# Quarters instead of halves for the Q projection, a halved last norm, and other places for the splits and the adaLN sums

**Trace summary.** The page is one execution under the profiler, slowest core; times in us unless marked ns, Lnnn a source line. Parts: engine busy times, 40 slices in busy tenths (PEclk is TensorE's granted clock), DMA queues, the critical chain, the costliest instruction groups (busy, mean ns, idle before and its releaser), DMA issues.

```text
span 1215.0 us, 23283 instructions
## 1 busy us (share of the span) xinstructions
PE 1016.9 (84%) x9242; PEld 430.4 (35%) x9242; DVE 273.2 (22%) x691; ACT 250.7 (21%) x489; POOL 67.5 (6%) x96
## 2 busy tenths in 40 slices
PE   6999998989966699999868866888997789877775
PEld 3877654544311144434212312222332124211111
DVE  1478465252100011112101100111111011100002
ACT  2531255222211022222211211111221112111111
POOL 0112036310000000000000000000000000000000
PEclk9999999989977899999978977888999889877767
DMA  9996773789999955999999999999999999999995
GB/s 342 398 377 221 169 297 116 281 322 421 421 421 420 420 239 233 422 421 421 421 420 421 421 422 421 422 420 421 421 421 420 421 421 392 421 420 422 421 420 216
DMA packets 75918, 454.61 MB, mean 374 GB/s; under 512 B 8996, under 2 KB 11044, under 8 KB 26600
## 3 DMA queue, kind: packets, MB, share of 16 engines
q1 hardware_dynamic: 70680, 435.11, 88.1%
q0 software_dynamic: 5168, 18.48, 4.2%
HBM read 452.51 MB, written 1.05 MB: 373 GB/s over the span
## 4 chain that ended last, share of the span: by engine, by line
DMA 57%; PE 33%; DVE 3%; SPq 2%; ACT 2%; issue 1%; POOL 1%; DVEq 0%; ACTq 0%; POOLq 0%
DMA warena<-in_w_gu 22%; PE psum L860 13%; DMA parena<-in_w_down 9%; DMA parena<-in_w_gu 8%; DMA work<-in_w_down 7%; DMA warena<-in_w_down 7%; PE psum L893 6%; PE psum L665 3%; DMA h<-in_w_ada 2%; PE psum L808 1%; DMA warena<-in_w_qkv 1%; PE psum L794 1%; PE psum L637 1%; PE psum L682 1%; PE psum L753 1%
## 5 line engine op out<-in xcount | busy, mean ns | idle before, releaser
L860 PE MATMUL psum<-warena,work 128*32 128x512 f32 x1776 | 260.1, 703 | 70.2 <-DMA warena<-in_w_gu 70.2
L860 PE MATMUL psum<-parena,work 128*32 128x512 f32 x984 | 143.4, 692 | 34.5 <-DMA parena<-in_w_gu 34.5
L1424 DVE TENSOR_SCALAR work<-psum 128x256 f32<-128x256 f32 x47 | 20.0, 425 | 659.2 <-PE psum L860 659.2
L860 PEld LDWEIGHTS psum<-warena,work 128*32 128x32 f32 x1776 | 53.3, 118 | 247.8 <-DMA warena<-in_w_gu 150.6
L893 PE MATMUL psum<-warena,work 128*32 128x256 f32 x1600 | 102.1, 383 | 23.8 <-DMA warena<-in_w_down 16.7
L1106 ACT ACTIVATE work<-work 128x256 f32<-128x256 f32 x47 | 19.6, 416 | 496.4 <-DVE work L1424 496.4
L893 PE MATMUL psum<-parena,work 128*32 128x256 f32 x1008 | 67.3, 397 | 15.0 <-DMA parena<-in_w_down 10.8
L860 PEld LDWEIGHTS psum<-parena,work 128*32 128x32 f32 x984 | 29.1, 116 | 134.9 <-DMA parena<-in_w_gu 78.6
L893 PEld LDWEIGHTS psum<-warena,work 128*32 128x32 f32 x1600 | 44.5, 109 | 66.5 <-DMA warena<-in_w_down 25.2
L808 PE MATMUL psum<-work 32*128 32x256 f32 x768 | 62.3, 444 | 0.6 <-ACT work L1115 0.6
L1106 ACT ACT_TABLE_LOAD x47 | 60.3, 1283 | 1.4 <-issue 0.5
(11 more groups left out here) (215 smaller groups left out, 1058.2 us busy)
## 6 DMA issues: line engine op xcount, KB each, us to landing
warena<-in_w_gu SPq DMA_DIRECT2D x144, 1024.0 KB, 26.7
parena<-in_w_gu SPq DMA_DIRECT2D x89, 1024.0 KB, 26.5
warena<-in_w_down SPq DMA_DIRECT2D x76, 1024.0 KB, 25.9
parena<-in_w_down SPq DMA_DIRECT2D x39, 1024.0 KB, 26.9
work<-in_w_gu SPq DMA_DIRECT2D x23, 1024.0 KB, 26.9
work<-in_w_down SPq DMA_DIRECT2D x13, 1024.0 KB, 26.8
warena<-in_w_ada SPq DMA_DIRECT2D x16, 512.0 KB, 12.0
warena<-in_w_qkv SPq DMA_DIRECT2D x4, 2048.0 KB, 32.2
```

Of the source, the lines that this page charges most:

```text
L860: mm = pe.matmul(gate_up[part_rows(q)], xgT[:, k % PC, k // PC, :], gate_and_up(unit[k], q), start=False, stop=(k == KC - 1))
L1424: dve.tensor_scalar(gate_sb, psum[:, GATE_UP, 0:PW], LIMIT, None, ALU.min).then_inc(swiglu, 1)
```

**Timings so far.**

| | before |
|---|---|
| time, median of 3 (lowest to highest) | 1215.38 us (1215.27 to 1216.29) |
| the profiled execution's own time | 1216.81 us |
| its span in the trace | 1215.0 us |
| PE busy | 1016.9 us (84%) |
| DVE busy | 273.2 us (22%) |
| ACT busy | 250.7 us (21%) |
| HBM read | 452.51 MB, 373 GB/s over the span |
| chain that ended last | DMA 57%, PE 33%, DVE 3%, SPq 2%, ACT 2%, issue 1%, POOL 1% |

**Computes.**

```python
sh1, sc1, g1, sh2, sc2, g2 = jnp.split((silu_c @ w_ada[i] + b_ada[i])[:, None, :], 6, axis=-1)
csh1, csc1, ... = jnp.split(silu_cc @ w_ada[i] + b_ada[i], 6)
hc = modulate(rms_norm(ctx, norm_g[i, 0]), csh1, csc1)
h = modulate(rms_norm(x, norm_g[i, 0]), sh1, sc1)
q, k, v = [split_heads(t) for t in jnp.split(h @ w, 3, axis=-1)]
kc, vc = [split_heads(t) for t in jnp.split(hc @ w[:, D_MODEL:], 2, axis=-1)]
y = neighbourhood_attention(q, k, v, kc, vc, rpb[j]) @ w_o[j]
x = x + g1 * rms_norm(y, norm_g[i, 1])
x = x + g2 * rms_norm(moe(modulate(rms_norm(x, norm_g[i, 2]), sh2, sc2), *moe_w), norm_g[i, 3])
```

**Patch.**

- The adaLN weights of shift and scale come in four quarters of four loads each, repacked on the host so that a load is contiguous; the computation of `a1`, the modulation of `hT` and the order of Q's matmuls follow the quarters. K's four weight blocks wait for one quarter each.
- K's first block goes to PSUM banks that Q does not hold, and it waits for `hT_hi_ready` in place of `proj_sb`.
- Splits of the weights and low parts of the tokens sit at other places among the ring's steps, and the four sums come after steps 3, 6, 9 and 12 in place of 2, 5, 8 and 11. The ring starts, as before, once all tokens are normalised (`xn_ready`).
- The Sqrt table is loaded right behind the first Sigmoid. Ten more `zero_bank` matmuls run at the start.
- The wait for `b_down`'s rows moves behind expert 0's gate-and-up matmuls. In the last expert four small matmuls follow each of six k-steps; their result is not used.
- The last norm works in halves of 512 columns: VectorE multiplies by `g2` while ScalarE takes the squares of another half, and each half is stored by itself.

```diff
-            for h in range(2):
-                for k in range(KC):
-                    sp.dma_start(ada_slot[h][k], w_ada0[:, k, :, h * BANK:(h + 1) * BANK]).then_inc(ada_in[h][k], 16)
-                if h == 1:
+            for h in range(QUARTERS):
+                for i in range(KC // 2):
+                    sp.dma_start(ada_pair[h][i], w_ada_first[h, i]).then_inc(ada_in[h][i], 16)
+                if h == QUARTERS - 1:
                     sp.dma_start(ctx_sb[:], ctx[0].rearrange("(t p) n -> p t n", p=P)).then_inc(ctx_in, 16)
-                for k in range(4 * h, 4 * h + 4):
+                for k in range(2 * h, 2 * h + 2):
                     sp.dma_start(wq_sb[:, k, :], wq[:, k, 0:D]).then_inc(wq_in[k], 16)
...
             for b in range(4):
-                sp.wait_ge(ada_used, KC * (1 + b // 2))
+                sp.wait_ge(ada_used, KC * (b + 1))
                 sp.dma_start(kv_blk[b], wq[:, :, D + b * BANK:D + (b + 1) * BANK]).then_inc(kv_in[b], 16)
...
-        SUM_AFTER = (2, 5, 8, 11)
-        SPLITS_AT = {(0, 4): (1,), (0, 6): (2,), (0, 7): (3,), (1, 2): (4,), (1, 5): (5,), (1, 7): (6,),
-                     (2, 2): (7,), (2, 5): (8,), (2, 7): (9,), (3, 1): (10,), (3, 3): (11,), (3, 6): (12,)}
+        SUM_AFTER = (3, 6, 9, 12)
+        SPLITS_AT = {(0, 0): (1,), (0, 2): (2,), (0, 4): (3,), (0, 7): (4,), (1, 0): (5,), (1, 2): (6,), (1, 5): (7,),
+                     (2, 0): (8,), (2, 3): (9,), (2, 6): (10,), (3, 0): (11,), (3, 2): (12,), (3, 5): (13,)}
+        TOKENS_AT = {(0, 0): (2, 3), (0, 3): (4, 5), (0, 5): (6, 7)}
...
-            zero_bank(6)
-            zero_bank(7)
-            for k in range(KC):
-                ada_part(0, k)
-                if k == 4:
-                    turn_tokens(0, 0)
...
-            q_part(0, range(4))
...
-            q_part(7, range(8))
+            for b in 3 * (6, 7, 2, 3):
+                zero_bank(b)
+            ada_part(0, range(KC))
+            for k in range(4):
+                turn_tokens(0, k)
+            turn_ada(0)
+            q_part(0, range(8))
+            for h in range(1, QUARTERS):
+                ada_part(h, range(KC))
+                q_part(2 * h - 1, range(4))
+                turn_ada(h)
+                q_part(2 * h - 1, range(4, 8))
+                q_part(2 * h, range(4))
+                if h == 1:
+                    for k in range(4, KC):
+                        turn_tokens(0, k)
+                if h == QUARTERS - 1:
+                    for k in range(4):
+                        turn_tokens(1, k)
+                q_part(2 * h, range(4, 8))
+            for k in range(4, KC):
+                turn_tokens(1, k)
+            q_part(7, range(8))
...
                         if k == 0 and blk == 0:
-                            pe.wait_ge(proj_sb, (4, 4, 6, 8)[j])
+                            pe.wait_ge(hT_hi_ready, 1)
...
-                            mm = pe.matmul(psum[:, j, :], lhsT, rhs, start=(k == 0 and i == 0),
+                            mm = pe.matmul(psum[:, kv_bank(blk, j), :], lhsT, rhs, start=(k == 0 and i == 0),
...
-            pe.wait_ge(bdown_in, 16 * PARTS)
...
+                        if last and 1 <= k < KC - 1:
+                            if k == 1:
+                                pe.wait_ge(y_ready, g + 1)
+                            for i in range(4):
+                                pe.matmul(psum[:, YB, PW:PW + P], ident[:], ident[:], start=True, stop=True)
+                    if e == 0:
+                        pe.wait_ge(bdown_in, 16 * PARTS)
...
+            act.wait_ge(csig_ready, 1)
+            act.activation(std[:, 10:11], csig[:, 0, 0:1], ACT.Sqrt)
...
             for k in range(KC):
                 act.copy(hT_hi_r[:, k, :], hT[:, k, :]).then_inc(hT_hi_ready, 1)
+                if k == 3:
+                    split_high(1)
+            split_high(2)
             for n in range(8):
                 take_group(n)
-            for s in range(1, 4):
-                split_high(s)
+            split_high(3)
...
                 step += 1
+                if cb == 3:
+                    split_low(14)
                 dve.wait_ge(ada_sum_ps, cb + 1)
...
-            for s in range(13, STEPS):
-                split_low(s)
+            split_low(STEPS - 1)
...
-            inverse_deviation(7, TA + 4 * TT + TT, 8, 10)
-            for t in range(TT):
-                dve.scalar_tensor_tensor(out=h2[:, t, :]..., in0=moe_acc(t), scalar=rstd[:, 8 + t:9 + t], in1=g2_row..., ...)
-                dve.tensor_tensor(h2[:, t, :], h2[:, t, :], x_sb[:, t, :], ALU.add).then_inc(fin_ready, 1)
+            dve.wait_ge(comb_ps, 1)
+            scaled_by_g2(0, 1)
+            scaled_by_g2(0, 0)
+            mean_square(0)
+            scaled_by_g2(1, 1)
+            scaled_by_g2(1, 0)
+            inverse(0)
+            mean_square(1)
+            for h in (1, 0):
+                finish(0, h)
+            inverse(1)
+            for h in (1, 0):
+                finish(1, h)
```

More of the change, by code:

```diff
@@ L58, with build @@
 PAIRS = HEADS // 2
-def build(nc, x, c_cols, ctx, w_ada, b_ada_cols, b_ada, norm_cols, norm_g, w_qkv, w_o, rpb,
+QUARTERS = KC // 2
+def build(nc, x, c_cols, ctx, w_ada_first, w_ada, b_ada_cols, b_ada, norm_cols, norm_g, w_qkv, w_o, rpb,
           w_router, b_router, w_gu, b_gu, w_down, b_down, out):
@@ L87, in build @@
         dn0 = KC * UNIT
-        ada_slot = [[warena[:, (KC * h + k) * D:(KC * h + k + 1) * D].rearrange("p (s n) -> p s n", s=2)
-                     for k in range(KC)] for h in range(2)]
+        ada_pair = [[warena[:, (KC * h + 2 * i) * BANK:(KC * h + 2 * i + 2) * BANK] for i in range(KC // 2)]
+                    for h in range(QUARTERS)]
         q_words = KC * BANK
@@ L114, in shift_at @@
         def shift_at(k, v):
-            return ada[:, k // 4 * KC + k % 4, v:v + 1]
+            return ada[:, k // 2 * 4 + k % 2, v:v + 1]
         def turned_at(v, k):
-            bank = ((2, 3), (0, 1))[k // 4][k % 2] if v == 0 else ((0, 1), (4, 5))[k // 4][k % 2]
+            bank = (0, 1)[k % 2] if v == 0 else ((0, 1), (4, 5))[k // 4][k % 2]
             at = k // 2 % 2 * SEQ
@@ L126, in q_at, with kv_bank @@
             return psum[:, (6, 7, 2, 3)[n // 2], n % 2 * SEQ:(n % 2 + 1) * SEQ]
+        def kv_bank(blk, j):
+            return (0, 1, 4, 5)[j] if blk == 0 else j
         def w_hi(s):
@@ L222, in build @@
             sem(n) for n in ("x_in", "ctx_in", "consts_in", "tables_in", "rows_in", "wo_in", "out_done"))
-        ada_in = [[sem(f"ada_in{h}_{k}") for k in range(KC)] for h in range(2)]
+        ada_in = [[sem(f"ada_in{h}_{i}") for i in range(KC // 2)] for h in range(QUARTERS)]
         wq_in = [sem(f"wq_in{k}") for k in range(KC)]
@@ L283, in moe_acc, with moe_half, halved @@
             return psum[:, COMB:COMB + PARTS, t * PW:(t + 1) * PW]
+        def moe_half(t, h):
+            return psum[:, COMB + 2 * h:COMB + 2 * h + 2, t * PW:(t + 1) * PW]
+        def halved(ap, h):
+            return ap[:, h * BANK:(h + 1) * BANK].rearrange("p (q n) -> p q n", q=2)
         def unit_at(start, u):
@@ L321, in _ @@
             sp.dma_start(x_sb[:], x[0].rearrange("(t p) n -> p t n", p=P)).then_inc(x_in, 16)
-            w_ada0 = w_ada[0, :, 0:2 * D].rearrange("(k p) (s n) -> p k s n", p=P, s=2)
             wq = w_qkv[0].rearrange("(k p) n -> p k n", p=P)
-            for h in range(2):
-                for k in range(KC):
-                    sp.dma_start(ada_slot[h][k], w_ada0[:, k, :, h * BANK:(h + 1) * BANK]).then_inc(ada_in[h][k], 16)
-                if h == 1:
+            for h in range(QUARTERS):
+                for i in range(KC // 2):
+                    sp.dma_start(ada_pair[h][i], w_ada_first[h, i]).then_inc(ada_in[h][i], 16)
+                if h == QUARTERS - 1:
                     sp.dma_start(ctx_sb[:], ctx[0].rearrange("(t p) n -> p t n", p=P)).then_inc(ctx_in, 16)
-                for k in range(4 * h, 4 * h + 4):
+                for k in range(2 * h, 2 * h + 2):
                     sp.dma_start(wq_sb[:, k, :], wq[:, k, 0:D]).then_inc(wq_in[k], 16)
@@ L404, in _ @@
             for t in range(TT):
-                sp.wait_ge(fin_ready, t + 1)
-                sp.dma_start(out[0, t * P:(t + 1) * P, :], h2[:, t, :]).then_inc(out_done, 16)
-            sp.wait_ge(out_done, 16 * TT)
+                for i, h in enumerate((1, 0)):
+                    sp.wait_ge(fin_ready, 2 * t + i + 1)
+                    sp.dma_start(out[0, t * P:(t + 1) * P, h * BANK:(h + 1) * BANK],
+                                 h2[:, t, h * BANK:(h + 1) * BANK]).then_inc(out_done, 16)
+            sp.wait_ge(out_done, 16 * 2 * TT)
         @block.gpsimd
@@ L446, in _ @@
                     pool.wait_ge(ada_step, (KC + 1) * (last // KC) + last % KC + 1)
-                pool.dma_start(ring[i % RING], w_ada[0, k * P:(k + 1) * P, (2 + cb) * D:(3 + cb) * D]) \
+                pool.dma_start(ring[i % RING], w_ada[0, k * P:(k + 1) * P, cb * D:(cb + 1) * D]) \
```

(105 more changed lines are left out.)

**After the run.** New time over old: 0.9924, so faster.

| | before | changed |
|---|---|---|
| time, median of 4 (lowest to highest) | 1215.84 us (1215.27 to 1216.63) | 1206.59 us (1205.93 to 1207.39) |
| ratio, 95% interval | | 0.9924 (0.9907 to 0.9941) |
| the profiled execution's own time | 1216.81 us | 1206.13 us |
| its span in the trace | 1215.0 us | 1204.4 us |
| DMA in the chain that ended last | 57% | 49% |

The two profiled executions lie 10.6 us apart in span, the medians 9.25 us. Two kernels among the experiments have the same code as the changed one up to expert 0, and their scores behind V start at 151.51 and 152.51 us against its 151.55, so a point in the front is known from one trace to about 1 us.

A forecast was written before the change was run, and what follows sets the result against it. TensorE was taken to bound the kernel before the experts, DMA among them with stretches of TensorE. Front 5, expert 0 3 and tail 1.5 us sum to 9.5 us, giving a forecast of 1205.5 us, range 1202 to 1210.

The forecast's parts named there:

- 5 us in the front: From the start through K and V: an earlier K and one more step ahead of the fourth sum end V about 5 us sooner.
- 3 us at expert 0: Expert 0's start: the 2.20 us b_down wait goes, first matmuls may run at full clock; weight stream restarts about 3 us sooner.
- 1.5 us at the end: Last norm: multiplying by g2 beside the squares and storing a half last should save about 1.5 us.
- the step: K and V: one more step of about 5.4 us lies ahead of the fourth sum, so V ends about 5 us sooner.
- the fourth sum as set by VectorE and the ring: Last adaLN sum during K and V: stays about 131.15 us, since VectorE and the ring set it.
- what limits K's start: K's first matmul: weights landing near 49 us become the limit; K starts near 52, 4.5 us sooner than 56.51.
- Q as done near 50 us: Q's matmuls ahead of K: end near 50 us, or near 60 in the feared slower case.
- The small matmuls of the last expert: Last expert: they fit between loads and give nothing.
- The way to a slower kernel that the forecast feared most: Front: TensorE idles between quarters at half clock, sums come late, front loses about 7 us; time 1218, chance of slower 0.03.

**Why the prediction was right, and where a step of it missed.**

The forecast was 1205.5 us (1202 to 1210), from 5 us in the front, 3 us at expert 0 and 1.5 us at the end. Measured were 1206.59 against 1215.84 us. (The three terms make 9.5 us, which from 1215.38 us gives 1205.9; the stated 1205.5 is 9.5 below the span of 1215.0.)

**The main cause** is in K and V: three of their steps of 5.4 us, no longer four, lie behind the fourth adaLN sum, which itself hardly moved (131.15 us before, 131.91 after). The scores behind V start at 151.55 in place of 157.48, 5.93 us sooner, more than half of the 10.6 us by which the traces differ: 5.63 for the step, 1.06 for the first scores, which also stand ahead of that sum now, less the 0.76. The forecast had the step (the sum stays, one more step of 5.4 us lies ahead of it, V ends about 5 us sooner) and left out the scores. With the sums alone put back the kernel took 1214.01 us (0.9990 of the kernel before, 0.9973 to 1.0007), V's scores started at 158.70, and TensorE stood 7.5 us at the sums in place of 0.7.

**It takes both halves of the front.** The new places alone, in the kernel before, took 1213.13 us and ended V 1.9 us sooner. The quarters with VectorE's old places took 1213.22 us and ended V 1.4 us later; that kernel kept the moved wait for b_down and the new last norm, which gained 1.7 and 2.4 us in its trace and so account for its lead over the kernel before. Together they end V 5.9 us sooner. The reason is a loop: by the code VectorE starts a vector only after TensorE has summed the last one, and GpSimd loads a slot of the ring only after VectorE has used it, so each sum hangs on the one before. The traces bear it out: the fourth sum came 19.8 to 20.8 us behind the third in the six kernels in which TensorE waited for it, wherever the third lay between 111.2 and 115.2 us, and in the changed kernel VectorE itself stood 2.27 us for a load of the ring in that time. With K starting at 56.50 the sum after step 3 comes at 78.50 and the fourth at 135.98; with K at 53.16 it comes at 75.15 and the fourth at 131.91. Without the moved sums the early K only waits for VectorE, 3.65 us at the first sum. The forecast took the fourth sum as set by VectorE and the ring whatever TensorE does. That rule is wrong, and that the sum stayed near 131 us is in part luck: the start and the places moved together. Moving each sum one further step later gave it all back: 1216.10 us.

**The step that missed: what limits K's start.** The forecast had K's weights, landing near 49 us, as the limit, and K at about 52, 4.5 us sooner. K started at 53.16, 3.35 us sooner, and the weights did not hold it: the copy of their first high part at 48.40 had no wait for a DMA, the last of the parts that K's first matmuls need was done near 52.6 (VectorE's first low part of the tokens), and Q's last matmuls ran from 49.89 to 53.51 with K right behind them. Q's chain was the limit before and after; the forecast took Q as done near 50 us and gave its chain no term. It began 6.9 us sooner (15.20 for 22.13), but three quarters of adaLN products cost more than the half that lay in this stretch before: 1.52 + 0.64 + 2 x 1.96 = 6.1 us for 3.9. A turn of four chunks of tokens, 1.04 us, moved in, and the second quarter's last load was waited for, 0.99 us; only the 0.59 us of zeroing banks 2 and 3 moved out. That the extra zeroing matmuls at the start and the earlier Sqrt table have a part in the earlier beginning is possible; neither was tried alone.

**Expert 0** was forecast at 3 us beyond the shift, and gave 2.4 (7.83 at the block after the DMA-bound stretch, less the 5.43 with which the gates came sooner). The 2.20 us wait for b_down went, the first 32 matmuls took 3.62 us in place of 6.43, and the stream's gap closed. With only this wait put back it took 169.66 us from the gates to that block, as before (169.67), against 167.27 in the changed kernel; the span was 1.8 us longer. New waits for VectorE took part of the gain inside the first block (1.11 and 1.28 us), but the weights streamed at 419 GB/s meanwhile. Between V's end and the gates 0.5 us were lost (5.93 to 5.43): eight of TensorE's zeroing matmuls took 1.89 us there in place of 1.04, at a granted clock of 0.72 from 240 to 244 us. The kernel before and the two with the b_down wait or the old norm put back had 1.00 there, and took 96.9 us from V's scores to the gates where the changed one took 97.4. Why the clock fell in this one alone is open.

**The end** was forecast at 1.5 us and gave 2.33 (12.79 to 10.46). With the old norm put back it took 12.8 us again, and the kernel 1209.94 us. The forecast had this term 0.8 us too small.

The sum by the traces is 5.43 + 2.40 + 0.44 + 2.33 = 10.6 us; the 0.44 arose in the weight-bound stretch from 424 to 1201 us, whose length varies by 0.7 us among the eight traces, so no cause is needed for it. The small matmuls of the last expert were forecast to give nothing; that was not tried alone.

The way to a slower kernel that the forecast feared most, TensorE idle between the quarters and at half its clock, did not come: behind the first quarter TensorE waited for one load only, 0.99 us, and its Q matmuls kept the pace of before, eight instructions in 1.9 to 2.0 us.

**What to carry to other kernels.**

When one engine consumes what another can only make after the last consumption, the two run as a loop. Count what is left behind the last exchange, and move the exchanges to where the earlier start lets the first one fall without a wait on either side; an earlier start or better places alone gave nothing or 2 us here, both together 6. Before moving an exchange, look at what stands behind it in the maker's program order: a split queued there cost TensorE 2.5 to 2.6 us each time. A wait for something needed only at the end of a stage belongs at that end, above all where the stage frees the places of a saturated stream.

**What the runs showed of the hardware.**

- A wait of 3.25 us ahead of expert 0 was followed by 32 matmuls in 5.31 us, against 3.62 without the wait; the granted clock over those 6 us was 0.72 against 1.00, part of the stretch at 1.2 and the rest at 2.4 GHz. The Trainium skill, "TensorE: Matmul & The Clock Gate", section "What's actually happening", says that activity releases a throttle that idleness brings back; the traces of this place agree. A wait in front of TensorE's work can thus cost more than its length.
- It does not always. In the changed kernel, behind its own new waits of 1.11 and 1.28 us, the granted clock from 259 to 265 us was 0.77, and 32 down matmuls took 3.24 us there against 1.93 in later blocks. With the old norm put back the same two waits stood at the same place, the granted clock was 1.00, and the 32 matmuls took 1.93 us. The code is the same up to there, so the clock behind a short wait is not settled by the wait alone.
- The front's loads moved faster once the adaLN weights came in runs of 4 KB per partition in place of 2 KB: 411 to 413 GB/s from 5 to 25 us in the six kernels with quarters, against 397 in the two with halves. The Trainium skill, "DMA: Bandwidth & Descriptors", section "Why small descriptors are slow (HBM only)", names a fixed cost per packet; the trace agrees in direction. No run isolated it: the order of the loads changed too.
